# High weights times both halves of the activations in one product on four cores, with the first half of `out` unsplit and the tokens shared out anew

### What does this kernel compute?

```python
u = rms_norm(x, g_mix); z = u @ w_in                      # 1024 -> 512 (recurrent) + 512 (gate) + 512 (pool)
xc = causal_dwconv(z_lru, w_conv_lru, b_conv_lru)         # 4 taps
r = sigmoid(blockdiag(xc, w_a) + b_a); i = sigmoid(blockdiag(xc, w_x) + b_x)
a = exp(-8 * r * softplus(-lam)); h_t = a_t * h_(t-1) + sqrt(1 - a_t**2) * i_t * xc_t   # over all tokens
y_lru = h * gelu(z_gate); y_pool = multiscale_pool(z_pool) # causal windows 2, 4, 8, 16
h = x + concat(y_lru, y_pool) @ w_out                     # 1024 -> 1024
v = rms_norm(h, g_ffn)
up = causal_dwconv(v @ w_up, w_conv_ffn, b_conv_ffn)      # 1024 -> 2 x 3072, 3 taps
h = h + (gelu(up[:3072]) * up[3072:]) @ w_down            # 3072 -> 1024
q = rms_norm(h, g_ple)
h = h + sigmoid(q @ w_ple_gate + b_ple_gate) * (p @ w_ple_proj)
return rms_norm(h, g_final)
```

### Which lines change?

- The tokens are shared out anew: own tokens of cores 6, 4, 2, 0, 1, 3, 5, 7 go from 300, 300, 282, 274, 260, 246, 226, 160 to 288, 288, 274, 266, 250, 240, 226, 216. The chunks of the recurrent stage change with them (2 chunks on core 2, where it had 3).
- Where `2 * WIN` fits a PSUM bank of 512 columns (cores 1, 3, 5 and 7), the high and the low activations lie side by side in one tile, and one matmul multiplies the high weights with both (`2 * WIN` columns); a second multiplies the low weights with the high activations (`WIN` columns). The low sum lies in the second half of the bank and is added outside TensorE. This holds in the second half of `out`, in `up` from q = 6 on, in all of `down`, and in `pg` but for its last tile.
- On these cores the half of `out` that reads the pooled channels uses unsplit f32 matmuls on the panel as it was loaded; its panels and activations are not split.
- From q = 6 on these cores read activations that already hold the norm's factor (`V`), made by VectorE and ScalarE during q = 2 to 4.

```diff
-SHAPES = (Shape((6,), 300, 324, 2, 3), Shape((4,), 300, 324, 2, 3),
-          Shape((2,), 282, 300, 3, 3), Shape((0,), 274, 392, 3, 4),
-          Shape((1,), 260, 360, 4, 3), Shape((3,), 246, 416, 4, 4),
-          Shape((5,), 226, 472, 4, 4), Shape((7,), 160, 512, 4, 4))
+SHAPES = (Shape((6,), 288, 308, 2, 4), Shape((4,), 288, 308, 2, 4),
+          Shape((2,), 274, 428, 2, 4), Shape((0,), 266, 372, 3, 3),
+          Shape((1,), 250, 456, 3, 4), Shape((3,), 240, 404, 4, 4),
+          Shape((5,), 226, 460, 4, 4), Shape((7,), 216, 512, 4, 4))
...
+SCALED = 6
+SCALED_AT = {2: (0, 1, 2), 3: (3, 4, 5), 4: (6, 7)}
...
+            PAIRED = 2 * WIN <= BANK
+            FIRST_OUT = DT // 2 if PAIRED else 0
...
+            if PAIRED:
+                YY = place("YY", [P, 2, DT, WIN], F32R, behind)
+                Yhi, Ylo = YY[:, 0, :, :], YY[:, 1, :, :]
+                behind += DT * tile
+            else:
+                Yhi = place("Yhi", [P, DT, WIN], F32R, x0)
+                Ylo = place("Ylo", [P, DT, WIN], F32R, behind)
...
+            UU = place("UU", [P, 2, DT, WIN], F32R, u_at)
+            Uhi, Ulo = UU[:, 0, :, :], UU[:, 1, :, :]
+            if PAIRED:
+                VV, V, Vhi, Vlo = YY, Y, Yhi, Ylo
...
+                def paired(bank, width, hi, lo, both, first, last):
+
+                    def low():
+                        return pe.matmul(ps[:, bank, width:2 * width], lo, both[:, 0, :], start=False, stop=False)
+
+                    def highs(stop):
+                        return pe.matmul(ps[:, bank, 0:2 * width], hi, both, start=first, stop=stop)
+
+                    if last:
+                        low()
+                        return highs(True)
+                    highs(False)
+                    return low()
...
-                for half in range(2):
+                for i in range(FIRST_OUT):
+                    n = AT["out", 0, i]
+                    pe.wait_ge(whole_in[n], 16)
+                    for e in range(2):
+                        m = 2 * i + e
+                        pe.wait_ge(*((pp_kept, m + 1) if m < GROUPS else (po_raw, m - GROUPS + 1)))
+                        for c in range(GROUPS):
+                            pe.wait_ge(po_raw, c + 1)
+                            mm = pe.matmul(ps[:, m, 0:WIN], whole[n][:, (c * 2 + e) * P:(c * 2 + e + 1) * P],
+                                           Y[:, GROUPS + c, :], start=c == 0, stop=False)
+                        step(mm, "out", 0, m)
+                for i in range(FIRST_OUT):
+                    n = FIRST_OUT + i
+                    pe.wait_ge(out_lo_done, i + 1)
+                    for e in range(2):
+                        m = 2 * i + e
+                        for c in range(GROUPS):
+                            pe.wait_ge(y_ready, c + 1)
+                            w = slice((c * 2 + e) * P, (c * 2 + e + 1) * P)
+                            hi, lo = out_high[n][:, w], out_low[n][:, w]
+                            if c:
+                                mm = paired(m, WIN, hi, lo, YY[:, :, c, :], False, c == GROUPS - 1)
+                            else:
+                                pe.matmul(ps[:, m, 0:WIN], hi, Yhi[:, c, :], start=False, stop=False)
+                                pe.matmul(ps[:, m, WIN:2 * WIN], hi, Ylo[:, c, :], start=False, stop=False)
+                                pe.matmul(ps[:, m, WIN:2 * WIN], lo, Yhi[:, c, :], start=False, stop=False)
+                        step(mm, "out", 1, m)
+                for half in range(0 if PAIRED else 2):
...
-                def full(n, bank, xs_hi, xs_lo, tiles, first, last, width, ready_sem=None, ready_from=0):
+                def full(n, bank, both, tiles, last, width, in_pairs, ready_sem=None, ready_from=0):
                     for k in tiles:
                         if ready_sem is not None:
                             pe.wait_ge(ready_sem, ready_from + k + 1)
                         w = slice(k % DT * P, (k % DT + 1) * P)
-                        mm = products(ps[:, bank, 0:width], high(n)[:, w], low(n)[:, w],
-                                      xs_hi(k), xs_lo(k), k == first, k == last)
+                        hi, lo, x = high(n)[:, w], low(n)[:, w], both[:, :, k, 0:width]
+                        if in_pairs:
+                            mm = paired(bank, width, hi, lo, x, k == 0, k == last)
+                        else:
+                            mm = products(ps[:, bank, 0:width], hi, lo, x[:, 0, :], x[:, 1, :], k == 0, k == last)
                     return mm
...
-                        mm = full(n, bank, lambda k: Uhi[:, k, :], lambda k: Ulo[:, k, :], range(DT), 0, DT - 1, WIN,
-                                  u_lo if q == 0 and stream == 0 else None)
+                        if PAIRED and q >= SCALED:
+                            if q == SCALED:
+                                pe.wait_ge(v_lo, DT)
+                            mm = full(n, bank, VV, range(DT), DT - 1, WIN, True)
+                        else:
+                            mm = full(n, bank, UU, range(DT), DT - 1, WIN, False,
+                                      u_lo if q == 0 and stream == 0 else None)
                         step(mm, name, q)
...
-                        mm = full(n, down_bank(m), lambda k: Fhi[:, k, :], lambda k: Flo[:, k, :],
-                                  range(i * DT, (i + 1) * DT), 0, FT - 1, OWN, f_ready if m == 0 else None)
+                        mm = full(n, down_bank(m), FF, range(i * DT, (i + 1) * DT), FT - 1, OWN, PAIRED,
+                                  f_ready if m == 0 else None)
...
-                    mm = full(n, pg_bank(m), lambda k: Uhi[:, k, 0:OWN], lambda k: Ulo[:, k, 0:OWN], tiles, 0, DT - 1,
-                              OWN, u_lo if m == 0 else None, DT)
+                    mm = full(n, pg_bank(m), UU, tiles, DT - 1, OWN, PAIRED and m < DT - 1,
+                              u_lo if m == 0 else None, DT)
...
-                for i in range(3):
+                for i in range(FIRST_OUT, 3):
...
-                    if m:
+                    if m and not PAIRED:
                         pooled_high(m - 1)
-                pooled_high(GROUPS - 1)
+                if not PAIRED:
+                    pooled_high(GROUPS - 1)
...
+                def z_low_out(q):
+                    act.wait_ge(pe_step, STEP["val", q])
+                    b = up_banks(q)
+                    a.activation(ZLO[q % 2][:], ps[:, b:b + 2, WIN:2 * WIN], ACT.Copy).then_inc(z_low, 1)
+
+                def scaled_high(m):
+                    act.wait_ge(v_raw, m + 1)
+                    a.activation(Vhi[:, m, :], V[:, m, :], ACT.Copy).then_inc(v_hi, 1)
...
+                def pg_low_out(m):
+                    act.wait_ge(pe_step, STEP["pg", m])
+                    if m >= 2:
+                        act.wait_ge(pg_out, m - 1)
+                    a.activation(SLO[m % 2][:], ps[:, pg_bank(m), OWN:2 * OWN], ACT.Copy).then_inc(pg_low, 1)
...
+                    gate_input(LAST, 0)
+                    scan_begun(LAST, 0)
+                    scan_input(LAST, 0)
+                    dve.wait_ge(pe_step, STEP["G", PIECES - 1])
+                    own_gate(0)
+                    own_gate(1)
+                    scan(LAST, 0)
+                    recurrence(LAST, 1)
+                    out_panel_low(FIRST_OUT)
...
+                        chain.link(v.tensor_tensor(H[:, m, :], ps[:, m, WIN:2 * WIN], H[:, m, :], ALU.add))
                     v.tensor_tensor(H[:, m, :], ps[:, m, 0:WIN], H[:, m, :], ALU.add).then_inc(h_ready, 1)
...
+                def up_summed(q):
+                    dve.wait_ge(z_low, q - SCALED + 1)
+                    b = up_banks(q)
+                    v.tensor_tensor(ZGV[q % 2][:], ps[:, b:b + 2, 0:WIN], ZLO[q % 2][:], ALU.add).then_inc(up_out, 1)
+
+                def scaled(m):
+                    v.scalar_tensor_tensor(V[:, m, :], H[:, m, :], col("g_ffn", m), RMS[0][:], ALU.mult, ALU.mult
+                                           ).then_inc(v_raw, 1)
+
+                def scaled_low(m):
+                    dve.wait_ge(v_hi, m + 1)
+                    v.tensor_tensor(Vlo[:, m, :], V[:, m, :], f32(Vhi[:, m, :]), ALU.subtract).then_inc(v_lo, 1)
...
+                    if PAIRED and q >= SCALED:
                         lo(n + RING)
+                        up_summed(q)
                         lo(n + RING + 1)
+                    else:
+                        if PAIRED:
+                            for m in SCALED_AT.get(q - 1, ()):
+                                scaled_low(m)
+                            for m in SCALED_AT.get(q, ()):
+                                scaled(m)
+                        if q >= 1:
+                            up_scaled(q)
+                        if q != 1:
+                            lo(n + RING)
+                            lo(n + RING + 1)
                     if q >= 1:
...
```

(75 more changed lines are left out.)

### What did one profiled run look like?

One profiled execution on the slowest core, in us unless ns is written; L12 is line 12 of the kernel. 1 busy time (PEld: TensorE's weight loads), 2 busy tenths in 40 slices (PEclk: granted clock), 3 DMA queues, 4 the chain that ended last, 5 costly groups with the idle time before them and its releaser, 6 DMA issues.

```text
span 416.2 us, 6400 instructions; the slowest of 8 cores (408.2 to 416.2 us)
## 1 busy us (share of the span) xinstructions
PE 392.4 (94%) x2545; PEld 372.5 (89%) x2545; DVE 281.4 (68%) x468; ACT 232.7 (56%) x364; POOL 11.9 (3%) x24
## 2 busy tenths in 40 slices
PE   4878789999999999999999999999999999999990
PEld 3878677777999999999999999999999999999990
DVE  2384747498947589887887878787855555445444
ACT  2257789384635667656565655656455554335550
POOL 0000400000000000000000000000000000000000
PEclk9798899999999999999999999999999999999997
DMA  3899999900014244554536354554556767510003
GB/s 107 227 281 336 363 310 302 365 8 0 2 52 140 66 150 126 178 160 146 190 118 199 119 187 138 167 160 144 183 171 205 207 199 213 189 54 0 2 0 125
DMA packets 18190, 65.42 MB, mean 157 GB/s; under 512 B 2016, under 2 KB 2144, under 8 KB 17888
## 3 DMA queue, kind: packets, MB, share of 16 engines
q1 hardware_dynamic: 18144, 64.85, 48.2%
HBM read 63.61 MB, written 1.23 MB: 156 GB/s over the span
## 4 chain that ended last, share of the span: by engine, by line
PE 86%; DMA 5%; SPq 4%; issue 2%; DVE 1%; ACT 1%
PE ps L542 71%; PE ps L651 8%; DMA rows_r<-x_rows 5%; PE ps L586 2%; PE ps L667 2%; SPq L466 1%; SPq L1514 1%; PE ps L775 1%; SPq L482 1%; SPq L458 1%; DVE OUT L1488 1%; PE ps L683 0%; ACT rows_r L826 0%; ACT R L866 0%; ACT I L869 0%
## 5 line engine op out<-in xcount | busy, mean ns | idle before, releaser
L542 PE MATMUL ps<-Uhi,whi 128*128 128x302 f32 (+1 forms) x416 | 126.1, 303 | 0.0
L542 PE MATMUL ps<-Ulo,whi 128*128 128x302 f32 (+1 forms) x416 | 125.6, 302 | 0.0
L542 PE MATMUL ps<-Uhi,wlo 128*128 128x302 f32 (+1 forms) x416 | 125.4, 301 | 0.0
L1128 DVE TENSOR_TENSOR wlo<-raw,whi 128x1024 fp32r<-128x1024 f32 x76 | 90.8, 1220 | 35.2 <-ACT whi L794 35.2
L794 ACT ACTIVATE whi<-raw 128x1024 fp32r<-128x1024 f32 x76 | 79.8, 1053 | 44.8 <-PE ps L542 44.7
L542 PEld LDWEIGHTS ps<-Ulo,whi 128*128 128x128 f32 x416 | 78.8, 189 | 0.1
L542 PEld LDWEIGHTS ps<-Uhi,wlo 128*128 128x128 f32 x416 | 78.8, 189 | 0.0
L542 PEld LDWEIGHTS ps<-Uhi,whi 128*128 128x128 f32 x416 | 78.3, 188 | 0.1
L542 PE MATMUL ps<-Fhi,wlo 128*128 128x300 f32 x192 | 57.7, 300 | 0.0
L542 PE MATMUL ps<-Fhi,whi 128*128 128x300 f32 x192 | 57.6, 300 | 0.0
L542 PE MATMUL ps<-Flo,whi 128*128 128x300 f32 x192 | 57.6, 300 | 0.0
(11 more groups left out here) (158 smaller groups left out, 599.8 us busy)
## 6 DMA issues: line engine op xcount, KB each, us to landing
raw<-panels SPq DMA_DIRECT2D x80, 512.0 KB, 4.2
whole<-panels SPq DMA_DIRECT2D x19, 512.0 KB, 18.5
opening<-first SPq DMA_DIRECT2D x6, 418.0 KB, 9.0
rows_r<-x_rows SPq DMA_DIRECT2D x4, 512.0 KB, 19.5
xraw<-x_chunks SPq DMA_DIRECT2D x4, 324.0 KB, 14.6
xs<-x_own SPq DMA_DIRECT2D x1, 1272.0 KB, 22.2
H<-h_own SPq DMA_DIRECT2D x1, 1208.0 KB, 7.8
out_tiles<-OUT SPq DMA_DIRECT2D x4, 300.0 KB, 3.2
```

Of the source, the lines that this page charges most:

```text
L542: mm = pe.matmul(out, w, x, start=first and i == 0, stop=last and i == 2)
L1128: v.tensor_tensor(low(n)[:], raw[slot(n)][:], f32(high(n)[:]), ALU.subtract).then_inc(panel_lo, 1)
```

### How long did it take before?

| | |
|---|---|
| time, median of 3 runs | 418.2 us (417.06 to 419.21) |
| the profiled execution's own time | 419.32 us |
| its span on the slowest core (core 4) | 416.2 us |
| spans of cores 0 to 7 | 408.2, 414.4, 412.9, 410.7, 416.2, 414.1, 413.1, 409.4 us |
| busy on core 4: TensorE, VectorE, ScalarE | 94%, 68%, 56% |
| chain that ended last on core 4 | PE 86%, DMA 5%, SPq 4% |

### Did it help?

Slower: a run takes 2.7% more time than it did.

The changed kernel takes 429.92 us (median of 4 runs, 426.55 to 431.59) against 418.38 us for the kernel before: a ratio of 1.0269, 95% interval 1.0233 to 1.0306. The profiled execution took 431.43 us, its slowest core 429.5 us. The ratios of the experiments are taken to executions of the kernel before that were measured beside them (416.8 us for the first four, 418.0 us for the fifth).

A forecast was written before the change was run, and what follows sets the result against it. TensorE was taken to bound every core through the gated MLP. Core sums of 401.6 (4), 400.6 (7) and about 397 us (5), with waits, gave a 402 to 404 us span, plus 3.1 us: 405 us, range 400.5 to 411.

The forecast's parts named there:

- Cores 4 and 6, with 12 fewer columns: 704 triples lose 11.6 us, shorter stream and narrower f32 stage 3 us; core 4 goes from 416.2 to 401.6 us.
- The price of a pair: Paired products on core 7: a triple of 333 ns becomes 311 ns, over 568 triples -12.3 us.
- the 7 us forecast: Core 5, which keeps its width: pairing the products saves 7 us.
- VectorE is busy 38.0 of 40 us, so the paired cores may wait, by 2 to 5 us: Inside `up` on core 5: low sums bring extra reads, so paired cores may wait for VectorE, estimated 2 to 5 us.
- The activations that hold the norm's factor: Scaled activations read by `up` on the paired cores: the forecast's sum gave them no term.
- The embedding gate (`pg`): Paired like the other stages; its gain had no separate figure, core 5's pairing as a whole being put at -7 us.
- Unsplit `out` at 195 ns for a triple of 333, -4.4 us on core 5: Unsplit f32 matmuls in `out`: 195 ns at 228 columns replaces a 333 ns triple, saving 4.4 us on core 5.
- Core 7's larger projections and pooling, +8.1 us: Core 7 grows by 56 columns: f32 matmuls of `P` and `G` +6.1 us, pooling and the tail +2 us.
- the low parts of `out` panels gone from VectorE's chain, -3.4 us on core 5 alone: Core 5: `out` panels no longer split, so their low parts leave its chain, saving 3.4 us.
- The end on core 4 or 7 at 402 to 404 us: Slowest core's span after waits: 402 to 404 us on core 4 or 7, with the time 3.1 us above it.
- The strongest way to the other side: Rival on core 7: VectorE needs 5.9 us per pair of `up` panels, time about 430 us; slower given 0.03.

The follow-up runs named there:

- the first four: New shares without pairing (415.6 us); changed kernel with `up` in triples and no scaled activations (413.5), ScalarE's high part ahead of the gelu (420.3), or `pg` in triples (424.0).
- the fifth: Changed kernel with both ScalarE's high part of the next gate panel ahead of the gelu and `pg` in triples: 417.8 us, ratio 0.9987.

### Why was the prediction wrong, point by point?

The main cause, outright: on the four cores that multiply the high weights with both halves of the activations in one product (that pair, for short), the work that pairing moves to ScalarE and VectorE was put into the order of these two engines in such a way that they hand work to each other in a ring of waits that is longer than TensorE's time. With the new token shares and no pairing the kernel took 415.6 us; with both it took 429.9 us. Moving one operation of ScalarE ahead of another inside `up`, with the same work on every engine, gave back 10.5 us in `up` and `down` on core 5 and brought the kernel to 420.3 us; with the same kind of chain removed from the embedding gate as well (three matmuls a product there again, a triple) it took 417.8 us, the time of the kernel before (ratio 0.9987, 0.9950 to 1.0024).

- **Cores 4 and 6, with 12 fewer columns.** It was said that core 4 comes to 401.6 us. It came to 400.8 us, core 6 to 402.8 us. Right for core 4: 0.458 ns a column and matmul carried over to the narrower tiles (300 matmuls of 290 columns in 40 us are 133 ns each). Core 6 fell by 10.3 us and not by 14.6.
- **The price of a pair.** A triple of 333 ns was to become 111 ns plus the wide product by its columns, 320 ns at 228 columns. Right: 125 pairs in 40 us are 320 ns each, once nothing holds TensorE up. `down` alone then fell from 64.5 to 61.2 us on core 5, and 18 turns in `up` gain an estimated 3.6 us more, close to the 7 us forecast; only what came with them cost more. But the price was worked out for the narrow cores alone. By the same prices a pair at core 3's 242 columns costs 484 x 0.458 + 111 = 333 ns, as much as a triple. In `down`, with the new shares alone against the kernel with the order changed, pairing took off 5.1 us on core 7 (216 columns), 3.3 us on core 5 (226), 1.5 us on core 3 (240) and 0.7 us on core 1 (250). Core 3, which ended last, had little to gain and all of the waits to pay.
- **"VectorE is busy 38.0 of 40 us, so the paired cores may wait, by 2 to 5 us."** This is the step that failed: the wait of the paired cores, put at 2 to 5 us. The share of busy time told of a limit, but not of its kind, and the size was guessed from it. After the change VectorE was busy 34.8 of 40 us and yet TensorE waited. What set the pace was the length of the ring, for each pair of `gate` and `val` panels (a turn): 0.3 us of gelu and 1.05 us of a panel's high part on ScalarE, then on VectorE the panel's low part, the sum from PSUM, the second low part, the product and the convolution's taps, which release the next gelu. That is 5.71 us a turn, against 5.16 us with the order changed. The sum had been ahead of the low parts, in time that VectorE spent waiting for the high part anyway; put between them it made the ring 0.54 us longer (5.17 to 5.71 us), which is read from the two traces; the sum alone was not put back. `up` grew by 9.7 us on core 5 and by 9.4 us on core 3, where a gain was forecast.
- **The activations that hold the norm's factor had no price in the sum.** VectorE makes them in 16 operations during q = 2 to 5 (the third to sixth pair of `gate` and `val` panels), when it is busy nearly all the time. On core 5 TensorE waited 1.0 us for a panel at q = 5 and 4.8 us for the last of these activations at q = 6, and then ran at 1.2 GHz until 4.6 us after the wait. Made and not used, they lengthened `up` from 129.1 to 131.7 us, and TensorE waited 0.9 us at q = 6. The other 3.9 us are again an order of work: the last two low parts, 0.7 us of VectorE, stand in its program so that they start 4.2 us after their input is ready, behind two panels' low parts and the taps.
- **The embedding gate (`pg`) was forecast to gain with the rest.** It lost 3.6 us on core 5: a copy on ScalarE and a sum on VectorE came into a chain in which each tile already passes between the two, 3.4 us a tile against TensorE's 2.6. In triples the stretch took 25.3 us again, as before.
- **Unsplit `out` at 195 ns for a triple of 333, -4.4 us on core 5.** Wrong too, and by a reading: 64 records of f32 matmuls were taken for 64 products of the program, which has 32. A product of 228 columns costs 12.33 us / 32 = 385 ns. The stage grew: 24.5 us with all of `out` in triples, 27.0 us with this half unsplit and the other paired. The Trainium skill, "FP8 and Floating Point Precision", section "TensorE Precision Notes", says that true FP32 goes through the array in four passes; worked out from that, 4 x 228 columns at 2.4 GHz is an estimated 380 ns, and the trace agrees. On core 7, though, the kernel that has it reaches `out` 7.5 us earlier; the next point says by what.
- **Core 7's larger projections and pooling, +8.1 us, and the low parts of `out` panels gone from VectorE's chain, -3.4 us on core 5 alone.** The stretch of core 7 ahead of `out` grew by 2.5 us with the shares alone (159.6 to 162.1 us) and shrank by 5.0 us in the changed kernel (to 154.6 us). Already in the kernel before TensorE waited 6.66 us there for VectorE, and the added f32 work went into that wait. With the shares alone the wait was 4.34 us, and the 16 products behind it ran at 0.50 of the clock, 6.06 us for 3.08. In the changed kernel the low parts of three `out` panels, 3.5 us of VectorE ahead of what TensorE waited for, are gone, and a scan of 2.5 us stands behind it and no longer ahead: the wait is gone, and with it 7.3 us. On core 5 the term can't be told from the 6 us by which that stretch moves from run to run.
- **The end on core 4 or 7 at 402 to 404 us.** Core 7 was forecast at 400.6 us and came to 417.4, core 5 at 397 and came to 428.9, core 3 was not worked out at all and ended last with 429.5 us.
- **The strongest way to the other side**, that VectorE with wider tiles needs 5.9 us a turn on core 7 by amount of work, gave 430 us, which is the time measured, by luck. The mechanism was another: the turn on core 7 was 5.64 us, and with only the order changed it was 4.96 us, VectorE's work being the same, and `up` on that core took 129.2 us instead of 137.1.

Core 5, stage by stage, the changed kernel against the new shares alone: the ring 10.5 us (5.6 in `up`, 4.9 in `down`), `pg` 3.6 us, `out` 2.5 us, and the rest of `up` 4.1 us (133.3 - 129.2), less 3.3 us gained by pairing in `down`. That is 17.4 us, and the spans differ by 428.9 - 411.7 = 17.2 us. The ring, `pg` and the gain in `down` are differences between kernels that were run. The rest of `up` is what is left over, and an estimate from the trace agrees with it: 4.8 + 1.0 us of waits and about 2 us of half clock, less 18 turns of 5.36 - 5.16 = 0.2 us gained by pairing, come to 4.2 us. The kernel with `up` in triples and without the scaled activations, but with pairing in `down`, was the fastest, at 413.5 us (ratio 0.9922).

### What carries over to other kernels?

When a change adds work to two in-order engines that feed each other, a busy share says too little: follow one turn through both programs, add up the longest ring of releases, and hold that against the pace of the engine that is meant to be the limit. An operation that fits into a wait costs nothing, and the same operation one place later costs all of its time. Before a row's time is divided by its count, check the count against the program's own number of products; an activation that has to be complete at a fixed point of TensorE's program is priced by when the busiest engine's order of work has it ready; and a price by width is worked out for every width, the widest first, as the time is that of the slowest core.

### What did the runs show of the hardware that was not expected?

- An f32 product with 128x128 weights stands in the trace as two matmul records and costs 385 ns at 228 columns, more than the 333 ns of three fp32r matmuls of that width.
- On core 5 TensorE's granted clock fell to 0.50 within a wait of 4.8 us inside `up` and stayed there until about 229.7 us, 4.6 us after the wait had ended. On core 7, with the new shares alone, 16 matmuls behind a wait of 4.34 us took 6.06 us, where they take 3.08 us with no wait.
- fp32r matmuls cost 0.111 us at 162 columns and at 228 columns alike, 0.133 us at 290 and 0.138 us at 302. A 456-column product followed by a 228-column one costs 0.320 us, the sum of the wide one by its columns and the narrow one at the floor.
